# From block 5 on, the mixer's input is made from a channels-by-tokens copy of x instead of by transposes

## What was changed

The host also passes `xT`, x with channels first, in blocks of 128 partitions x 8 x 512 tokens. From block 5 on, the rows are still loaded and their squares still summed; rstd of each tile is then written to DRAM and read back broadcast to all partitions, `xT` is loaded (2 MB per block, on SyncE's queue, from 0.35 of the merge stage on, into `hT` and `xin`), and VectorE makes `xnT` in eight products. Scaling, transposes and copies of these tiles go away. The row loads behind the stores are issued ten units later, not five.

```diff
+XT0 = 5
     def pre_norm(self, b, i, lag=2):
-        self.norm_tile("m", b, i, lag)
+        if b < XT0:
+            self.norm_tile("m", b, i, lag)
+            return
+        self.square("m", b, i)
+        v = self.at["norm", "m", b, i]
+        self.xin_free = ("sumsq", v + 1)
+        self.norm_scaled[v] = ("xt", 8 * (b - XT0 + 1))
+        self.later(lag, lambda: self.put("rsave", b, i, v))
+
+    def xt_load(self, b):
+        self.put("xtload", b, self.xin_free)
+        self.xin_free = ("xt", 8 * (b - XT0 + 1))
+
+    def xt_extras(self, b):
+        return [(0.35, lambda: self.xt_load(b))] if XT0 <= b < self.NBT else []
+
+    def xt_scales(self, b):
+        return [((lambda c=c: self.put("xtscale", b, c)), None) for c in range(8)]
...
-        self.later(0 if b < 3 else 5, lambda: self.put("xw", b, i, "sp" if b < 3 else "pool"))
+        self.later(0 if b < 3 else 10, lambda: self.put("xw", b, i, "sp" if b < 3 else "pool"))
...
     def trs(self, b):
+        if XT0 <= b < self.NBT:
+            return self.xt_scales(b)
         return [((lambda i=i: self.pre_tr(b, i)), None) for i in self.pre_tiles(b)]
...
-                self.weave(self.bg_units(b) + self.merge_units(b), [], extras=self.pre_slow(4, 2) if b == 2 else ())
-                self.weave(self.q_units(b + 1) + self.wout_units(b), self.trs(nt))
+                self.weave(self.bg_units(b) + self.merge_units(b), [], extras=self.pre_slow(4, 2) if b == 2 else self.xt_extras(b + 2))
+                self.weave(self.q_units(b + 1) + self.wout_units(b), self.trs(nt), lead=0.0 if b == 2 else 0.05,
+                           until=1.0 if b == 2 else 0.7)
...
+        xt_lo = hT[:, :, :].rearrange("p a b -> p (a b)").bitcast(F32).rearrange("p (c t) -> p c t", c=6)
+        xt_hi = xin[:, :].rearrange("p (c t) -> p c t", c=2)
+        r_all = gmix[:, 0:512]
...
+                elif name == "xtload":          # SyncE
+                    b, prev = a
+                    nt = xt_tokens(b)
+                    sp.wait_ge(*full(at["dn", b - 3, 1, 1, 3]))
+                    handle.dma_start(out=xt_lo[:, :, 0:nt], in_=xT_d[b][:, 0:6, 0:nt]).then_inc(xt_in, 16)
+                    sp.wait_ge(*early_of(prev))
+                    handle.dma_start(out=xt_hi[:, :, 0:nt], in_=xT_d[b][:, 6:8, 0:nt]).then_inc(xt_in, 16)
...
+                elif name == "rsave":           # GpSimd
+                    b, i, v = a
+                    pool.wait_ge(*rstd_done(v))
+                    saved += 1
+                    handle.dma_start(out=s_r[b, i * 128:(i + 1) * 128].rearrange("(p o) -> p o", o=1),
+                                     in_=st[:, v % NST:v % NST + 1]).then_inc(r_out, 16)
+                elif name == "xtload":          # GpSimd
+                    b = a[0]
+                    nt = xt_tokens(b)
+                    pool.wait_ge(r_out, 16 * saved)
+                    pool.wait_ge(scaled, at["scaled", "m", XT0 - 1, 3])
+                    if b > XT0:
+                        pool.wait_ge(xt_done, 8 * (b - XT0))
+                    handle.dma_start(out=r_all[:, 0:nt], in_=s_r[b, 0:nt].unsqueeze(0).to_broadcast([128, nt])).then_inc(r_in, 16)
...
+                if b >= XT0:                    # TensorE, ahead of what reads xnT
+                    pe.wait_ge(xt_done, 8 * (b - XT0 + 1))
+                else:
+                    for i in range(t0 // 128, (t1 + 127) // 128):
+                        pe.wait_ge(area_free, at["tr", "m", b, i])
...
+                elif name == "xtscale":         # VectorE
+                    b, c = a
+                    nt = xt_tokens(b)
+                    dve.wait_ge(const_in["gmt"], 16)
+                    dve.wait_ge(xt_in, 32 * (b - XT0 + 1))
+                    dve.wait_ge(r_in, 16 * (b - XT0 + 1))
+                    dve.wait_ge(*full(at["gate", b - 2, 7, 1]))
+                    src = xt_lo[:, c, 0:nt] if c < 6 else xt_hi[:, c - 6, 0:nt]
+                    handle.scalar_tensor_tensor(out=xnT[b % 2][:, c, 0:nt], in0=src, scalar=gmt[:, c:c + 1], in1=r_all[:, 0:nt],
+                                                op0=ALU.mult, op1=ALU.mult).then_inc(xt_done, 1)
```

More of the change, by code:

```diff
@@ L117, in __init__ @@
         self.last_cg = self.last_up = -1
-        self.xin_free = self.last_y = 0
+        self.xin_free, self.last_y = ("scaled", 0), 0
         self.ucopies = 0
@@ L224, in square @@
         self.at["norm", kind, b, i] = v
-        self.put("square", kind, b, i, v, self.slot_tr[i] if kind != "y" else 0, self.norm_scaled.get(v - NST, 0))
+        self.put("square", kind, b, i, v, self.slot_tr[i] if kind != "y" else 0, self.norm_scaled.get(v - NST, ("scaled", 0)))
     def scale(self, kind, b, i):
@@ L230, in scale @@
         v = self.at["norm", kind, b, i]
-        self.norm_scaled[v] = n
+        self.norm_scaled[v] = ("scaled", n)
         if kind == "m" or (kind == "e" and EARLY.index((b, i)) % 5 == 0):
-            self.xin_free = n
+            self.xin_free = ("scaled", n)
         self.put("scale", kind, b, i, v)
@@ L595, in build_program @@
     gmix_d = din("gmix", [128, D])
+    gmt_d = din("gmt", [128, 8])
+    xT_d = din("xT", [NBT, 128, 8, 512])
     gffn_d = din("gffn", [128, D])
@@ L612, in build_program @@
     s_x1 = nc.dram_tensor("s_x1", [4, 128, D], F32).ap()
+    s_r = nc.dram_tensor("s_r", [NBT, 512], F32).ap()
     es = ExitStack()
@@ L629, in build_program @@
         ident = sb("ident", [128, 128], BF16)
+        gmt = sb("gmt", [128, 8], F32)
         bg16 = sb("bg16", [128, 16], F32)
@@ L679, in build_program @@
         er_ready = sem("er_ready")
-        const_in = {n: sem(f"{n}_in") for n in ("rbias", "bg16", "cw", "cm", "cvt", "gffn", "gfin", "gmix", "ident")}
+        const_in = {n: sem(f"{n}_in") for n in ("rbias", "bg16", "cw", "cm", "cvt", "gmt", "gffn", "gfin", "gmix", "ident")}
         const_made = sem("const_made")
@@ L683, in build_program @@
         moved = sem("moved")
+        r_out = sem("r_out")
+        r_in = sem("r_in")
+        xt_in = sem("xt_in")
+        xt_done = sem("xt_done")
         sumsq = sem("sumsq")
@@ L740, in tok, with xt_tokens, early_of, rstd_done @@
             return slice((b * 4 + i) * 128, (b * 4 + i) * 128 + 128)
+        def xt_tokens(b):
+            return 256 if b == NBT - 1 else 512
+        def early_of(how):
+            return {"scaled": scaled, "sumsq": sumsq, "xt": xt_done}[how[0]], how[1]
+        def rstd_done(v):
+            return rstd, v + 1
         def weight_src(g):
@@ L762, in _ @@
             consts = {"rbias": (rbias, rb_d), "bg16": (bg16, bg16_d), "cw": (cw, cw_d), "cm": (cm, cm_d),
-                      "cvt": (cvt, cv_d), "gffn": (gffn, gffn_d), "gfin": (gfin, gfin_d)}
+                      "cvt": (cvt, cv_d), "gmt": (gmt, gmt_d), "gffn": (gffn, gffn_d), "gfin": (gfin, gfin_d)}
             for name, *a in steps:
@@ L783, in _ @@
                     b, i, _, prev = a
-                    sp.wait_ge(scaled, prev)
+                    sp.wait_ge(*early_of(prev))
                     handle.dma_start(out=xin[:, :], in_=x_d[tok(b, i), :]).then_inc(xin_in, 16)
@@ L803, in _ @@
                     handle.dma_start(out=head_stage[h], in_=rpbx_d[:, h, :, :]).then_inc(head_in[h], 16)
+                elif name == "xtload":
[3 more added lines that the diff above has]
+                    handle.dma_start(out=xt_lo[:, :, 0:nt], in_=xT_d[b][:, 0:6, 0:nt]).then_inc(xt_in, 16)
+                    sp.wait_ge(*early_of(prev))
+                    handle.dma_start(out=xt_hi[:, :, 0:nt], in_=xT_d[b][:, 6:8, 0:nt]).then_inc(xt_in, 16)
                 elif name == "move":
@@ L819, in _ @@
             pool = Eng(handle)
+            saved = 0
             def cast(g, dst, src):
@@ L862, in _ @@
                     b, i, _, prev = a
-                    pool.wait_ge(scaled, prev)
+                    pool.wait_ge(*early_of(prev))
                     handle.dma_start(out=xin[:, :], in_=x_d[tok(b, i), :]).then_inc(xin_pool, 16)
+                elif name == "rsave":
[12 more added lines that the diff above has]
+                    handle.dma_start(out=r_all[:, 0:nt], in_=s_r[b, 0:nt].unsqueeze(0).to_broadcast([128, nt])).then_inc(r_in, 16)
                 elif name == "store":
@@ L898, in normed @@
                     pe.wait_ge(moved, 16)
-                for i in range(t0 // 128, (t1 + 127) // 128):
-                    pe.wait_ge(area_free, at["tr", "m", b, i])
+                if b >= XT0:
[3 more added lines that the diff above has]
+                        pe.wait_ge(area_free, at["tr", "m", b, i])
                 return hT if b == 0 or (b == 3 and not after_move) else xnT[b % 2]
@@ L1044, in _ @@
                         act.wait_ge(*free(at["wo", b, i, 1]))
-                    act.wait_ge(scaled, st_free)
+                    act.wait_ge(*early_of(st_free))
                     if kind == "y":
@@ L1341, in run_layer @@
         "gmix": np.ascontiguousarray(np.broadcast_to(g_mix[None, :], (128, D))),
```

(2 more changed lines are left out.)

## The program it belongs to

```python
def trunk(x, ...):                      # D_MODEL 1024, 10 sequences of 8192 tokens
    x = x + mixer(rms_norm(x, norm_mix_g[i]), ...)
    x = x + swiglu(rms_norm(x, norm_ffn_g[i]), w_ffn_in[i], w_ffn_down[i])
    return rms_norm(x, norm_final_g)

def rms_norm(x, g):
    return x * lax.rsqrt(jnp.mean(x * x, axis=-1, keepdims=True) + RMS_EPS) * g

def mixer(xn, ...):
    q, k, v, u, bg, cg, gl = split(xn @ w_in)     # xn is contracted over its 1024 channels
    a = neighbourhood_attention(q, k, v, rpb)
    c = bg * short_conv(cg * u, conv_w)
    g_a, g_c = split(sigmoid(gl + b_gate))
    return (g_a * (a @ w_attn_branch) + g_c * (c @ w_conv_branch)) @ w_out
```

## Where the time went without the edit

| | |
|---|---|
| timed executions | 4804.95, 5045.54, 5148.9 us (median 5045.54) |
| profiled execution, its time and its span | 4806.97 us, 4805.3 us |
| cores in the profiled execution | 4793.5 to 4805.3 us, granted clock 0.988 to 0.991 |
| TensorE busy | 4638.0 us, 97% |
| VectorE, ScalarE, GpSimd busy | 2267.9, 1364.2, 552.0 us |
| chain that ended last | 92% TensorE, 3% DMA |
| DMA | 815.34 MB, mean 170 GB/s |
| a 1024 KB weight load, issue to landing | 5.4 to 11.0 us (median by weight) |

### Its profile

How to read it: one execution, slowest core, us unless ns; L and a number is a source line. 1 busy time by engine, 2 the same in 40 slices (tenths; PEclk the granted TensorE clock), 3 DMA queues, 4 the chain that set the end, 5 groups by cost and what they waited for, 6 DMA issues and landing times.

```text
span 4805.3 us, 74157 instructions; the slowest of 8 cores (4793.5 to 4805.3 us)
## 1 busy us (share of the span) xinstructions
PE 4638.0 (97%) x26296; PEld 2277.1 (47%) x26296; DVE 2267.9 (47%) x3613; ACT 1364.2 (28%) x2113; POOL 552.0 (11%) x904
## 2 busy tenths in 40 slices
PE   4788999999999999999999999999999999999998
PEld 2343445454444445454545454545444444445443
DVE  4343545454545444444545454545454544445443
ACT  2322323232232323223222232322223222222211
POOL 2001010101111010101010101010101101010200
PEclk8999999999999999999999999999999999999999
DMA  9969954545545454545454545454554545445543
GB/s 205 158 142 212 196 195 146 189 155 176 175 160 171 162 182 158 170 168 181 151 186 148 191 138 188 150 192 149 183 164 170 173 158 181 157 163 172 186 159 128
DMA packets 181668, 815.34 MB, mean 170 GB/s; under 512 B 16320, under 2 KB 63040, under 8 KB 117184
## 3 DMA queue, kind: packets, MB, share of 16 engines
q1 hardware_dynamic: 102528, 664.31, 41.0%
q0 software_dynamic: 78784, 146.29, 13.6%
HBM read 797.43 MB, written 76.02 MB: 182 GB/s over the span
## 4 chain that ended last, share of the span: by engine, by line
PE 92%; DMA 3%; issue 1%; DVE 1%; ACT 1%; SPq 1%; another core or an unknown queue 1%; POOL 0%; DVEq 0%; ACTq 0%; POOLq 0%
PE ps L888 69%; PE ps L986 15%; PE ps L1003 3%; PE ps L1018 2%; PE ps L921 2%; DMA sb_ring<-s_win 1%; DMA sb_xin<-x 1%; DMA sb_xw<-x 1%; SPq L800 0%; ACT sb_pexp L1106 0%; DVE sb_pT L1270 0%; DMA y<-sb_xw 0%; DMA s_x<-sb_xw 0%; DMA sb_ring<-s_wout 0%
## 5 line engine op out<-in xcount | busy, mean ns | idle before, releaser
L888 PE MATMUL ps<-sb_mx,sb_ring 128*128 128x512 bf16 x6688 | 1495.4, 379 | 0.3 <-DVE sb_hT L1246 0.3
L888 PE MATMUL ps<-sb_xnT,sb_ring 128*128 128x512 bf16 (+1 forms) x6112 | 1370.3, 379 | 27.7 <-ACT sb_tmp L1089 21.0
L888 PEld LDWEIGHTS ps<-sb_mx,sb_ring 128*128 128x128 bf16 x6688 | 651.4, 98 | 722.9 <-issue 1.1
L888 PEld LDWEIGHTS ps<-sb_xnT,sb_ring 128*128 128x128 bf16 x6112 | 592.3, 98 | 731.3 <-issue 56.5
L986 PE MATMUL ps<-sb_ring,sb_hT 128*128 128x512 bf16 x3520 | 787.9, 379 | 0.0
L1099 ACT ACTIVATE sb_tmp<-ps 128x512 f32<-128x512 f32 x440 | 262.6, 597 | 948.6 <-PE ps L888 948.3
L986 PEld LDWEIGHTS ps<-sb_ring,sb_hT 128*128 128x128 bf16 x3520 | 340.7, 98 | 381.6 <-issue 1.4
L1240 DVE SCALAR_TENSOR_TENSOR sb_tmp<-sb_tmp,ps 128x512 f32<-128x512 f32 x440 | 302.5, 688 | 458.9 <-ACT sb_tmp L1099 458.3
L1217 DVE SCALAR_TENSOR_TENSOR sb_tmp<-sb_tmp,ps 128x512 f32<-128x512 f32 x320 | 219.6, 687 | 585.0 <-PE ps L888 556.3
L850 POOL TENSOR_SCALAR sb_st<-sb_st 128x1 f32<-128x1 f32 x244 | 54.6, 224 | 3419.7 <-ACT sb_xntm L1052 2629.0
L1089 ACT ACTIVATE sb_tmp<-ps,sb_bg 128x512 f32<-128x512 f32 x320 | 219.5, 687 | 664.8 <-PE ps L888 601.5
(11 more groups left out here) (98 smaller groups left out, 3079.8 us busy)
## 6 DMA issues: line engine op xcount, KB each, us to landing
sb_ring<-s_wfi SPq DMA_DIRECT2D x220, 1024.0 KB, 5.7
sb_ring<-s_win SPq DMA_DIRECT2D x200, 1024.0 KB, 7.6
sb_ring<-s_wfd SPq DMA_DIRECT2D x80, 768.0 KB, 4.3
sb_ring<-s_wfd SPq DMA_DIRECT2D x80, 640.0 KB, 4.0
sb_ring<-s_wbr SPq DMA_DIRECT2D x40, 1024.0 KB, 5.4
sb_ring<-s_wout SPq DMA_DIRECT2D x40, 1024.0 KB, 11.0
y<-sb_xw POOLq DMA_DIRECT2D x76, 512.0 KB, 6.7
sb_xw<-x POOLq DMA_DIRECT2D x72, 512.0 KB, 8.8
```

The source lines that it names most:

```text
L888: ins = handle.matmul(out_ap, l, m, start=(start and k == 0), stop=(stop and k == n - 1), skip_group_check=not (start and stop))
```

## Timing with the edit

The kernel now needs 1.4% more time.

The kernel after takes 1.0145 times the time of the kernel before, 95% interval 1.0113 to 1.0178: 4865.99 and 4889.53 us beside 4804.95 to 4809.72 us. The profiled execution took longer, 4911.64 us (span 4910.1 us), in part because the granted clock of its slowest core, 4, fell to between 0.92 and 0.74 in the last 210 us; so its rows tell where TensorE waits, and the ratio tells how much the change costs.

The account below looks back on a forecast made before the run. TensorE was taken to bound the kernel where the change acts; 4805 us less 30 for transposes plus 3 for waits gave about 4778 us, 8 times in 10 between 4760 and 4805.

Parts of the forecast that it names:

- the rest lies off TensorE's path: Beyond the transposes: VectorE's work, later row loads and the 2 MB copies; only a few us of wait expected.
- the 35 MB of the copy: In the weights' queue: 2 MB per block adds about 35 MB to 815 MB; weights should not run out.
- Taking away the transposes: Mixer's input from block 5 on: 66 tiles at 0.45 us leave TensorE, 30 us, 0.6% of 4805 us.
- 3 for waits: TensorE at the first k: up to 1 us of wait in some blocks, a few us in all.
- No engine or transfer sets TensorE's pace: From 1000 to 4500 us TensorE waited for others 1.1 us; only its own queue's work moves the end.
- bring nothing: Row loads issued later relieve GpSimd, for which TensorE does not wait, so they gain no time.
- weights run four groups ahead and should not run out: Weights' queue: some four groups ahead, a 1 MB load landing in 5 to 11 us, despite the copy.
- The strongest way to the other side: Copy or weights land late, TensorE waits some 11 us in 17 blocks, about 4960 us; over 2% slower: 0.04.
- A product was put at 0.65 us: VectorE, q and w_out stretch: eight 128x512 products per block, each half of a scaling, 5.2 us in all.

## Afterwards

### Why the prediction was wrong

It forecast 4778 us, 0.6% less than before, with 4760 to 4805 us as its range; measured was 1.45% more, about 4878 us. Within 2% it is, as forecast, but on the other side.

**What costs the time: the stores of rstd.** From block 5 on, each of 66 tiles writes its 128 values of rstd to DRAM, 4 bytes from each partition. With these stores left out, and so rstd left out of the mixer's input, but all else as changed, the kernel took 0.9924 of the time before (4775 to 4778 us); with them, 1.0145. They cost 0.0221 x 4812 = 106 us (85 to 127 by the two intervals). Put into the kernel before alone, they made it 1.0226 times as long (1.0117 to 1.0334). The step that failed is the list of what the change adds: the prediction said that the rest lies off TensorE's path, counted there the products and the 35 MB of the copy, and put the 34 kB of stores at nothing by never naming them.

**Taking away the transposes: right, and of about the right size.** The sum took 30 us off for 66 tiles at 0.45 us and added 3 for waits, 27 us in all. Without the stores of rstd the kernel was 37 us faster than the one before (0.0076 x 4812; 23 to 51 by the interval). That it also landed within 3 us of 4778 us is partly luck, since the kernel before took 4810 to 4815 us beside it and not 4805.

**"No engine or transfer sets TensorE's pace": true of the kernel before only.** There TensorE waited 1.1 us between 1000 and 4500 us. After, it waited 69.5 us on the slowest core. After a store of rstd the DMA engines moved 0.18 MB in 10 us, at 18 GB/s, where the same stretch without the stores moved 2.11 MB, at 211 GB/s. The two 1 MB weight loads issued around it landed in 14.6 and 16.8 us instead of 4.7 and 4.8. The backlog then moves while y is stored, a tile of y lands in 13.1 us instead of 6.4, GpSimd's queue waits for it in front of a row load, its sums come late, and ScalarE's gates and TensorE stop behind them. After a stop the granted clock fell to 0.50 in a stretch of 4 us. A slack that was read before the change says little when the change itself slows all transfers.

The Trainium skill (DMA: Bandwidth & Descriptors, Specifications) says that transfers under 512 B are below line rate because of a read-modify-write. The trace agrees that such stores are slow, with a median of 8.1 us to landing on core 1 for 512 bytes in pieces of 4; that a read-modify-write is the reason no run shows. The Trainium skill (DMA: Bandwidth & Descriptors, Anatomy of one DMA) puts the fixed cost of a DMA issued from GpSimd at about 2 us. By that, as an estimate, 66 of them on a queue for which TensorE did not wait would cost nothing; what the runs show is that another queue's transfers stop with them, and the measurement decides.

**The row loads ten units later "bring nothing": wrong in this kernel.** With the row loads put back to five units behind the stores of y and all else as changed, the kernel took 1.0424 of the time before. The later loads let one sum pass before GpSimd waits for y, and without them the change would have cost 2.8% more. With the row loads twenty units behind, GpSimd waited for no store of y, yet the ratio stayed at 1.0148: TensorE then waited for the ring of weights, 30.7 us in 23 waits of 1.3 us, and was busy for 4623.5 us with the same 25768 matmuls that took 4600.4 us without the stores of rstd. So "weights run four groups ahead and should not run out" fell too, but through the stores of rstd, not through the copy.

**The copy's collision with the stores of y.** The strongest way to the other side, as the prediction put it, was the copy or the weights behind it landing late. The copy is not the cause: held back until y had landed, it left the kernel at 4929 us, with y still landing in 11.6 us; with the copy loaded but no stores of rstd TensorE waited 2.1 us between 1000 and 4500 us; and with the stores of rstd but no copy the `s_wbr` weights landed in 15.8 us, against 5.4 before.

**VectorE.** A product was put at 0.65 us. Seven of eight took 0.74 us, and the second of each block, beside a sum on GpSimd, 1.76 us. That is 7.0 us a block instead of 5.2 and cost nothing that the runs show.

What stays open: why a store in pieces of 4 bytes holds up transfers of the other queue, and whether the number of pieces, their size or the DRAM lines that they share does it. The cost is not the same on all cores either: in the profiled execution cores 0 and 1 waited only 3.3 and 10.2 us for gates between 1000 and 4200 us, with the same stores, where the slowest core waited 45.3 us. The traces connect this with the neighbour core: up to 2700 us cores 0 and 1 issued the stores just ahead of y 9 to 19 us apart, cores 4 and 5 mostly within 4 us. The last section has the numbers; no run moved one core's stores to test it.

### What to carry to other kernels

Cost a small transfer by what it does to the transfers beside it: read the GB/s in the 10 to 20 us behind it, not its bytes or its own landing. When a change adds a DMA in pieces of a few bytes per partition, list it as a term of its own, and look at what large transfer falls due right behind it. If a stop moves to another wait when one queue is freed, as here from the gates to the weights, look for the cause upstream of both.

### What the runs showed of the hardware that was not expected

One store of 128 pieces of 4 bytes let the 16 DMA engines fall to 22 and 4 GB/s in the two stretches of 6 us behind it, with up to 2 MB of weight loads issued and waiting:

```profile
2464.00:2470.00 6.00, 5.95 (x38) 3.03 (x37) 3.23 (x6) 1.62 (x2) 0.28 (x1) 1.00 1.65 22
2470.00:2476.00 6.00, 5.95 (x42) 3.05 (x42) 2.40 (x4) 0.68 (x1) 0.00 (x0) 1.00 0.17 4
...
2482.00:2488.00 6.00, 5.57 (x26) 2.38 (x26) 4.17 (x5) 2.99 (x5) 2.88 (x5) 1.00 1.01 360
```

The columns are the stretch and its length in us, the busy us of PE, PEld, DVE, ACT and POOL, then the granted clock, the DMA share and GB/s. A busy share of DMA (1.65 in the first row, 16 engines counted as 1) can thus mean packets that hang, not bytes that move.

How long the engines stand goes with the neighbour core's store. Counted from each core's own start, core 5 issued its store 0.7 us ahead of this one of core 4; core 1 issued its store of the same block 10.1 us ahead of core 0. On core 0 the weight loads behind the store landed in 8.3 and 9.6 us, on core 4 in 14.6 and 16.8. DMA traffic of core 0 in the 10 us from 3.4 us behind its store, where core 4 moved 0.18 MB from 3.3 us behind its own:

```profile
DMA packets 128, 1.03 MB, mean 103 GB/s; under 512 B 2, under 2 KB 2, under 8 KB 2
```

Over the five kernels with all 66 stores and all their cores, the 16 us behind the last store of a full block moved a median of 0.39 MB where the neighbour (0 with 1, 2 with 3, 4 with 5, 6 with 7) stored within 1 us, 0.52 MB at 4 to 6 us, 1.48 MB at 6 to 9 us and 1.88 MB at 9 to 12 us. These are 640 stores, the distances counted from each core's own start. Distance (up to 12 us) and bytes have a correlation of 0.83 for these pairs, and of at most 0.07 for any other pairing of cores. This is read from traces and was not tested by a run; what the two cores share is open.
